# The second tile of x in halves, products with high parts first, and weight splits moved behind evictions 5 to 7

## The edit

The second tile of `xT` (k = 1) is loaded, copied and subtracted in two halves of 512 tokens. TensorE takes the products with the high parts of `actT` for a cut's or half's groups of tokens first, behind a wait for the high parts only, and then, behind a wait for the low parts, those with the low parts. It does so for the cuts of the first tile from the second on, and for both halves of the second tile; the later tiles are as before. The counts that other engines wait for are moved by one (`x_done`). In the evictions, the three splits of the `kb` weights stand behind evictions 5, 6 and 7 instead of 3, 4 and 5.

```diff
+X_HALVES = 2
+def x_done(k):
+    return FIRST_CUTS + (k + X_HALVES - 1 if k else 0)
...
             def first_pass(s, i, t):
+                first_hi_part(s, i, t)
+                return first_lo_part(s, i, t)
+
+            def first_hi_part(s, i, t):
...
                 pe.matmul(PS[:, t, :], actT_hi[:, k, tok], hi[:, cols], start=k == 0, stop=False)
                 pe.matmul(PS[:, t, :], actT_hi[:, k, tok], lo[:, cols], start=False, stop=False)
+
+            def first_lo_part(s, i, t):
...
                 return pe.matmul(PS[:, t, :], actT_lo[:, k, tok], hi[:, cols], start=False, stop=k == KT - 1)
 
             for c in range(1, FIRST_CUTS):
+                toks = range(X_CUTS[c] // P, X_CUTS[c + 1] // P)
+                pe.wait_ge(act_hi, c)
+                for t in toks:
+                    first_hi_part(0, 0, t)
                 pe.wait_ge(act_lo, c + 1)
-                for t in range(X_CUTS[c] // P, X_CUTS[c + 1] // P):
-                    first_pass(0, 0, t)
-            for s in range(3):
+                for t in toks:
+                    first_lo_part(0, 0, t)
+            wait_split(pe, FIRST["va"])
+            for h in range(X_HALVES):
+                toks = range(h * TT // 2, (h + 1) * TT // 2)
+                pe.wait_ge(act_hi, x_done(0) - 1 + h + 1)
+                for t in toks:
+                    first_hi_part(0, 1, t)
+                pe.wait_ge(act_lo, x_done(0) + h + 1)
+                for t in toks:
+                    last = first_lo_part(0, 1, t)
+            last.then_inc(slot_used, 1)
+            for s in range(1, 3):
...
@@ ScalarE
-            for k in range(1, KT):
+            x_hi(1, slice(0, HALF), xT_in[1])
+            x_hi(1, slice(HALF, SEQ), xT_half)
+            split_hi(1)
+            for k in range(2, KT):
                 x_hi(k, slice(0, SEQ), xT_in[k])
-                if k in (1, 3, 5):
+                if k in (3, 5):
                     split_hi((k + 1) // 2)
...
-                if 3 <= t < 6:
-                    split_hi(FIRST["kb"] + t - 3)
+                if t >= 5:
+                    split_hi(FIRST["kb"] + t - 5)
             split_hi(7)
@@ VectorE
-            for k in range(1, KT):
-                dve.wait_ge(act_hi, FIRST_CUTS - 1 + k)
+            for h in range(X_HALVES):
+                dve.wait_ge(act_hi, x_done(0) - 1 + h + 1)
+                x_lo(1, slice(h * HALF, (h + 1) * HALF))
+            lo(FIRST["va"] + 1)
+            for k in range(2, KT):
+                dve.wait_ge(act_hi, x_done(k) - 1)
                 x_lo(k, slice(0, SEQ))
-                if k == 1:
-                    lo(FIRST["va"] + 1)
@@ SyncE
-                sp.dma_start(xT[:, k % X_RING, :], x_by_dim[:, k, :]).then_inc(xT_in[k], 16)
+                if k == 1:
+                    sp.dma_start(xT[:, 1, 0:HALF], x_by_dim[:, 1, 0:HALF]).then_inc(xT_in[1], 16)
+                    sp.dma_start(xT[:, 1, HALF:], x_by_dim[:, 1, HALF:]).then_inc(xT_half, 16)
+                else:
+                    sp.dma_start(xT[:, k % X_RING, :], x_by_dim[:, k, :]).then_inc(xT_in[k], 16)
```

More of the change, by code:

```diff
@@ L372, in hybrid_block @@
         xT_part = [sem(f"xT_part{i}") for i in range(FIRST_CUTS)]
+        xT_half = sem("xT_half")
         w_first, first_hi, first_lo, first_x = sem("w_first"), sem("first_hi"), sem("first_lo"), sem("first_x")
@@ L521, in first_pass @@
                 pe.matmul(PS[:, t, :], actT_hi[:, k, tok], lo[:, cols], start=False, stop=False)
+            def first_lo_part(s, i, t):
+                hi, lo = parts(FIRST["va"] + s)
+                k = 2 * s + i
+                cols = slice(i * BLOCK, (i + 1) * BLOCK)
+                tok = slice(t * P, (t + 1) * P)
                 return pe.matmul(PS[:, t, :], actT_lo[:, k, tok], hi[:, cols], start=False, stop=k == KT - 1)
             for c in range(1, FIRST_CUTS):
+                toks = range(X_CUTS[c] // P, X_CUTS[c + 1] // P)
+                pe.wait_ge(act_hi, c)
+                for t in toks:
+                    first_hi_part(0, 0, t)
                 pe.wait_ge(act_lo, c + 1)
-                for t in range(X_CUTS[c] // P, X_CUTS[c + 1] // P):
-                    first_pass(0, 0, t)
-            for s in range(3):
+                for t in toks:
[11 more added lines that the diff above has]
+            for s in range(1, 3):
                 wait_split(pe, FIRST["va"] + s)
-                for i in range(1 if s == 0 else 0, 2):
-                    pe.wait_ge(act_lo, FIRST_CUTS + 2 * s + i)
+                for i in range(2):
+                    pe.wait_ge(act_lo, x_done(2 * s + i))
                     for t in range(TT):
@@ L535, in _ @@
             wait_split(pe, FIRST["va"] + 3)
-            pe.wait_ge(act_lo, FIRST_CUTS + KT - 1)
+            pe.wait_ge(act_lo, x_done(KT - 1))
             for t in range(TT):
@@ L1679, in _ @@
             lo(*unit("va"))
-            pool.wait_ge(act_lo, FIRST_CUTS + KT - 1)
+            pool.wait_ge(act_lo, x_done(KT - 1))
             own_tok = slice(OWN * P, SEQ)
@@ L1781, in _ @@
                 if k >= X_RING:
-                    sp.wait_ge(act_lo, FIRST_CUTS + k - X_RING)
-                sp.dma_start(xT[:, k % X_RING, :], x_by_dim[:, k, :]).then_inc(xT_in[k], 16)
+                    sp.wait_ge(act_lo, x_done(k - X_RING))
+                if k == 1:
[3 more added lines that the diff above has]
+                    sp.dma_start(xT[:, k % X_RING, :], x_by_dim[:, k, :]).then_inc(xT_in[k], 16)
                 if k in (1, 3, 5):
```

## The computation

```python
h = rms_norm(x, g_mix)
proj = h @ w_in
...
(qa, ka, va, fa, qb, kb, vb, ib, fb, ob, ga, gb) = jnp.split(proj, split_points, axis=-1)
...
x = x + hybrid_mixer(x, ...)
x = x + swiglu_ffn(x, g_ffn[l], w_gate[l], w_up[l], w_down[l])
```

## Where the time went without the edit

| | value |
|---|---|
| time, median of 3 runs | 405.93 us |
| time of the profiled execution | 407.2 us |
| its span, slowest core (core 5) | 405.4 us |
| spans of the cores 0 to 7 | 403.1, 401.9, 401.2, 403.7, 401.2, 405.4, 403.0, 403.7 us |
| mean granted TensorE clock, cores 0 to 7 | 0.996, 1.000, 1.000, 0.995, 1.000, 0.996, 0.996, 0.996 |
| busy: TensorE, VectorE, ScalarE, GpSimd | 98%, 65%, 54%, 16% |
| chain that ended last | PE 72%, DVE 15%, DMA 8%, ACT 3% |
| TensorE's waits for low parts of `actT` | 3.3 us in 2 waits, the longest 2.2 us |

### One profiled run, no edit

The page is one execution under the profiler, slowest core; times in us unless marked ns, Lnnn a source line. Parts: engine busy times, 40 slices in busy tenths (PEclk is TensorE's granted clock), DMA queues, the critical chain, the costliest instruction groups (busy, mean ns, idle before and its releaser), DMA issues.

```text
span 405.4 us, 5108 instructions; the slowest of 8 cores (401.2 to 405.4 us)
## 1 busy us (share of the span) xinstructions
PE 395.3 (98%) x2022; PEld 322.4 (80%) x2022; DVE 262.5 (65%) x296; ACT 216.9 (54%) x266; POOL 65.1 (16%) x59
## 2 busy tenths in 40 slices
PE   7799999999999999999999999999999999999996
PEld 6688878888888889888887778897567878888885
DVE  2560033543799412766639867769686999999881
ACT  3657551711132351406377766448649998787670
POOL 1032351020422020794210201000000000000000
PEclk9899999999999999999999999999999999999999
DMA  6999754021001114640244768796499999999911
GB/s 165 320 309 325 225 111 164 0 104 53 27 35 44 53 52 143 195 156 2 101 158 152 263 209 312 242 302 231 112 333 316 314 358 338 326 324 339 340 70 52
DMA packets 24136, 77.79 MB, mean 192 GB/s; under 512 B 3968, under 2 KB 5148, under 8 KB 24112
## 3 DMA queue, kind: packets, MB, share of 16 engines
q1 hardware_dynamic: 22712, 76.25, 56.4%
q10 hardware_dynamic: 1032, 0.86, 1.3%
q0 software_dynamic: 368, 0.35, 0.3%
HBM read 76.86 MB, written 0.53 MB: 191 GB/s over the span
## 4 chain that ended last, share of the span: by engine, by line
PE 72%; DVE 15%; DMA 8%; ACT 3%; issue 1%; SPq 1%; DVEq 0%; ACTq 0%
DVE W_lo L437 12%; PE PS L456 7%; PE PS L458 7%; PE PS L457 7%; DMA W_raw<-w_slots 6%; PE PS L469 4%; PE PS L470 4%; PE PS L471 4%; PE PS L744 3%; PE PS L520 3%; PE PS L521 3%; PE PS L522 3%; PE PS L494 3%; PE PS L496 2%; DMA xT<-x_by_dim 2%; PE PS L495 2%
## 5 line engine op out<-in xcount | busy, mean ns | idle before, releaser
L952 ACT ACTIVATE W_hi<-W_raw 128x1024 fp32r<-128x1024 f32 x113 | 116.8, 1057 | 66.2 <-PE PS L471 19.0
L437 DVE TENSOR_TENSOR W_lo<-W_raw,W_hi 128x1024 fp32r<-128x1024 f32 x104 | 123.4, 1225 | 44.0 <-ACT W_hi L952 43.7
L456 PE MATMUL PS<-W_hi,actT_hi 128*128 128x512 f32 x128 | 49.9, 390 | 0.3 <-DVE W_lo L437 0.3
L458 PE MATMUL PS<-W_hi,actT_lo 128*128 128x512 f32 x128 | 49.8, 389 | 0.0
L457 PE MATMUL PS<-W_lo,actT_hi 128*128 128x512 f32 x128 | 49.8, 389 | 0.0
L437 POOL TENSOR_TENSOR W_lo<-W_raw,W_hi 128x1024 fp32r<-128x1024 f32 x9 | 26.5, 2953 | 99.0 <-ACT W_hi L952 99.0
L877 PE MATMUL PS<-W_hi,h_hi 128*128 128x512 f32 (+1 forms) x96 | 36.6, 382 | 0.0
L879 PE MATMUL PS<-W_hi,h_lo 128*128 128x512 f32 (+1 forms) x96 | 35.7, 372 | 0.0
L878 PE MATMUL PS<-W_lo,h_hi 128*128 128x512 f32 (+1 forms) x96 | 35.7, 371 | 0.0
L520 PE MATMUL PS<-W_hi,actT_hi 128*128 128x512 f32 x62 | 25.2, 406 | 3.3 <-DVE actT_lo L1244 3.3
L456 PEld LDWEIGHTS PS<-W_hi,actT_hi 128*128 128x128 f32 x128 | 24.0, 188 | 5.3 <-DVE W_lo L437 0.4
(11 more groups left out here) (246 smaller groups left out, 706.6 us busy)
## 6 DMA issues: line engine op xcount, KB each, us to landing
W_raw<-w_slots SPq DMA_DIRECT2D x125, 512.0 KB, 9.1
X<-x SPq DMA_DIRECT2D x8, 512.0 KB, 14.0
xT<-x_by_dim SPq DMA_DIRECT2D x7, 512.0 KB, 9.2
W_raw<-w_slots SPq DMA_DIRECT2D x2, 256.0 KB, 5.2
rstd_bc<-rstd_row ACTq DMA_DIRECT2D x1, 512.0 KB, 6.6
x_own<-x SPq DMA_DIRECT2D x1, 512.0 KB, 8.2
G_raw<-w_gates SPq DMA_DIRECT2D x1, 448.0 KB, 9.6
real_rows<-real SPq DMA_DIRECT2D x1, 272.0 KB
```

The lines of the kernel that those rows point to most:

```text
L437: return engine.tensor_tensor(lo, raw(n), hi.bitcast(F32), ALU.subtract)
L456: pe.matmul(PS[:, t, :], actT_hi[:, k, tok], hi[:, cols], start=k == 0, stop=False)
L458: last = pe.matmul(PS[:, t, :], actT_lo[:, k, tok], hi[:, cols], start=False, stop=k == KT - 1)
L952: act.activation(parts(n)[0], raw(n), ACT.Copy).then_inc(hi_set, 1)
```

## On the chip

The kernel needs nearly the same time, 0.47% less.

The changed kernel took 403.94 us (median of 14 runs, 401.88 to 450.46), the kernel before 406.68 us (median of 14 runs beside them). The ratio is 0.9953 with a 95% interval of 0.9932 to 0.9973: 0.47% faster, about 1.9 us. Left out of the ratio are one run of the changed kernel at 450.46 us, in which one die ran at a granted clock of 0.84 to 0.90, and three of the kernel before at 424.74 to 460.52 us.

What follows compares the result with a forecast made beforehand. TensorE is held in the opening by x's arrival and splitting: 2.7 us of waits plus 1.6 of clock, 4.3 together, capped near 4.2 by row statistics; 405.9 - 4.2 + 0.4 = 402.1 us, 8 in 10 between 400.6 and 404.6.

Steps and rivals of the forecast that it cites:

- Waits in the opening, 2.7 us: Opening: TensorE starts high-part products when high parts exist, 0.8 us earlier at the first tile, 2.7 us in all.
- The third tile: Opening: the second tile's products end near 17.6, just behind the third's low parts at 17.30, so no new wait.
- The clock, 1.6 us: Behind the second-tile pause, TensorE's clock of 0.53 for 3.6 us costs about 1.6 us; with short idles it should hold.
- The cap by the row statistics: After the opening: reciprocal stays at 44.07, transpose moves from 49.21 to about 45.0, capping the gain near 4.2 us.
- The sum: Whole kernel: 405.9 - 4.2 + 0.4 for what is lost on the way = 402.1 us.
- Eviction 6 in time: ScalarE's evictions: with weight splits behind evictions 5 to 7, eviction 6 (bank 6) is in time for the gate products.
- 0.4 us lost on the way to the end: Later stages start from what TensorE has done, so most of the gain reaches the end; 0.4 us is lost.
- The way to a slower kernel: Squeezed evictions come late, TensorE waits ahead of the gate products and its clock falls there: about 407.5 us.

## Looking back

### Why the change brought less than predicted

The kernel is 0.47% faster (ratio 0.9953, 0.9932 to 0.9973), from 406.68 to 403.94 us in medians, because TensorE's pauses in the opening shrink and its clock falls on fewer cores behind them: in the profiled executions the next pass, on the `kb` weights, starts at 57.2 instead of 61.25 us on the median core. It is not 4 us faster because the time is that of the slowest core, and there this kb pass starts at 60.48 instead of 62.30 us: a cut of x that landed late (about 2 us) and a wait for the last eviction (1.4 us) set that core back. In other executions another core is the slowest, and in the two longest its clock had fallen. The prediction was 402.1 us, 3.8 us less than before.

- **Waits in the opening, 2.7 us, right in kind.** The forecast let TensorE start on the products with high parts as soon as those exist. On the core it was made for, the two waits of 3.3 us became one of 0.65. One size in it was off: the second tile's first half was to land at 11.5 us, and its copy began at 8.90. But before the change, the whole tile's copy had begun at 12.26 there, the latest of eight cores (11.02 to 12.26), so part of the difference is that core's late x and not the halves. The waits before were 1.8 to 3.3 us in total on the eight cores, with a median of 2.4, and 0 to 1.7 us after, with a median of 0.25: about 2.1 us on the median core. The third tile, for which no new wait was forecast, brought 0.2 us on two cores.
- **The clock, 1.6 us, right for the cores where it had fallen, and not in every execution.** Before, it was 0.53 to 0.66 from 14.8 to 18.4 us on five of eight cores; in the profiled execution of the changed kernel, 1.00 on all eight. The Trainium skill, page "TensorE: Matmul & The Clock Gate", section "What's actually happening", has the low rate as the default, which activity releases; the 0.53 behind a pause of 2.19 us and the 1.00 behind one of 0.65 agree. But the length of the pause does not settle it: in the kernel before, one core waited 2.29 us and kept 1.00, and another fell behind 1.87. In two of the changed kernel's thirteen runs below 410 us, the longest ones, the slowest core's mean clock was 0.995 and 0.996, as where it had fallen before; and with the same opening and the statistics' DMAs one eviction later, one core waited 1.77 us for a late cut and had 0.85 from 8.6 to 20 us. With the second tile whole but high parts first the clock held on all cores, and with the halves in the old order on cores 0 to 5: each part alone shortens or removes a pause.
- **The cap by the row statistics, wrong without harm.** The reciprocal of the row statistics was to stay at 44.07 and hold the transpose behind it at 45.0, which capped the gain at 4.2 us. But 44.07 was the latest of eight cores (41.28 to 44.07); after the change it came at 40.85 to 43.09, and the transpose ran at 43.91 to 46.00.
- **The sum: the step that failed.** Its 4.2 us were worked out on one core, the slowest of one execution, and taken, less 0.4, off the kernel's time, as if no other core could become the slowest. The time is 1.8 us above the slowest span (407.2 against 405.4), so 402.1 us asked for 400.3 us or less on every core, while the best cores before had 401.2 us. That core did gain 5.25 us at the start of the kb pass, more than forecast. But it had been the slowest because its x came late in that execution, its clock fell, and it lost 1.3 us more between that mark and the end. The slowest core's mark moved by 1.8 us only (62.30 to 60.48), its span by 3.2 (405.4 to 402.2), and the execution read before was itself 1.3 us longer than the median of 405.93 from which the 4.2 were taken. Another execution has another unlucky core. On the three cores whose clock had held, the gain at that mark was 2.6 and 2.9 us on two, and core 4 lost 0.9. On a third chip, over 12 runs against 17, the median of all core spans fell by 1.9 us and that of the slowest core by 1.6: there even the typical core gained less than half of what was forecast, and why is open.
- **"Eviction 6 in time": right, and one eviction short.** The forecast checked the eviction (counted from 0) that the first half of the gate products needs, and it is in time on every core. The second half needs eviction 7, the last, and ahead of that now stand the statistics' two DMA issues and a split. On two cores of eight (one of eight on another chip) one of these issues took 2.15 to 2.49 us instead of 0.44, and TensorE waited 1.2 to 1.7 us. With that split moved behind eviction 7 a stall of 2.51 us cost 0.45 us; with the DMAs moved behind it, no core waited. With the splits left where they had stood no core waited for eviction 7 either, but ScalarE idled up to 1.73 us for weights that had not landed, and three cores waited 0.6 to 1.7 us for eviction 6.
- **0.4 us lost on the way to the end: on this chip nothing was.** From the start of the kb pass to the end every core takes 341.7 to 342.2 us in both kernels, the slowest before excepted (343.1). On the two other chips the changed kernel and its variants take 351.4 to 359.7 us for it, at a lower clock, and no trace of the kernel before shows what is lost there.
- **The way to a slower kernel** named this eviction wait, ahead of the gate products, with a fall of the clock. The wait came, on few cores, and the mean clock stayed 0.999 there, so the clock did not fall with it.

What stays open: how much of the run time the eviction wait costs. Without the runs above 430 us, the variants with the second split or the DMAs behind eviction 7 were 2.5 and 1.7 us below the kernel before, and the whole change 1.6 us on another chip; two of the three have an interval, 0.9872 to 1.0004 and 0.992 to 0.9983, and these overlap. And what stretches the issue is not known: in all four stretches above 2 us SyncE began to issue a weight load 0.2 to 0.4 us ahead of the two statistics issues or between them. But other cores had the same coincidence (one with 51.56 and 51.79 us) and an issue of 0.44 us, and with the splits left where they had stood, issues took 1.74 and 1.80 us with SyncE's last one 1.3 to 1.4 us ahead of the first of the two.

### What to carry to other kernels

Where the time is the slowest of eight cores, work a sum out on all of them, the median core first, and then ask what makes one core worse than it; a core that is slowest in one execution was partly unlucky there, and its bad luck is not the change's to remove. When a pipeline stage moves forward by some microseconds, check every consumer behind it, not only the next one: here the slack of the last eviction, 3.7 us of gate products, went to a DMA issue and a split. It is worth trying to keep DMA issues out of the instruction stream between two evictions: with them behind the last one no core waited in the one execution profiled, though a gain in time was not shown.

### What the runs showed that was not expected

- The issue of a DMA of 65.5 KB on ScalarE's queue took 0.44 us on most cores and up to 2.51 us on others, with sizes between too, and ahead of an eviction or a split the engine did nothing meanwhile. Each issue of SyncE beside it took 0.33 us.
- The copy of the second tile, which waits for its data, begins more than 1 us apart on the cores of one execution (11.02 to 12.26 us before), and so does that of the first tile's last cut (7.14 to 9.04 us on the eight cores of the changed kernel).
- A fallen clock does not need a pause: on the third chip cores 6 and 7 ran the changed kernel's opening without any wait for x, and their granted clock was 0.91 and 0.93 from 12.7 to 14.8 us and 0.81 from 14.8 to 22 us.
- A pause does not always bring a fall: with the second tile whole, core 0 waited 1.9 us, and in the kernel before core 2 waited 2.29 us, and both kept a clock of 1.00.
